# Prompt attention of a hybrid decoder step: transpositions two steps behind the scores, products three steps behind

**Trace summary.** One profiled execution on the slowest core, in us unless ns is written; L12 is line 12 of the kernel. 1 busy time (PEld: TensorE's weight loads), 2 busy tenths in 40 slices (PEclk: granted clock), 3 DMA queues, 4 the chain that ended last, 5 costly groups with the idle time before them and its releaser, 6 DMA issues. The chain is left out here.

```text
span 3814.0 us, 53203 instructions
## 1 busy us (share of the span) xinstructions
PE 3642.3 (95%) x19730; PEld 2811.7 (74%) x19730; DVE 2210.0 (58%) x3476; ACT 1004.5 (26%) x2225; POOL 1734.7 (45%) x1501
## 2 busy tenths in 40 slices
PE   8999999998899999999999889999989999999999
PEld 5777777776678888878868666666667788887887
DVE  4666566666356555576642136666655655556666
ACT  3334443334211111100001025556541111111002
POOL 0121112211136999943421116566533399996442
PEclk9999999999799999999999999999999999999999
DMA  4011111110331221262333300000033212214522
GB/s 157 29 46 40 34 40 29 45 40 23 95 114 45 74 74 56 82 201 84 82 113 74 85 28 14 1 1 2 1 114 97 83 51 69 68 61 133 160 76 85
DMA packets 298385, 258.03 MB, mean 68 GB/s; under 512 B 30362, under 2 KB 274195, under 8 KB 296147
## 3 DMA queue, kind: packets, MB, share of 16 engines
q1 hardware_dynamic: 292484, 248.42, 21.3%
q0 software_dynamic: 2048, 5.25, 0.5%
q10 hardware_dynamic: 3650, 1.64, 0.2%
HBM read 208.25 MB, written 51.08 MB: 68 GB/s over the span
## 5 line engine op out<-in xcount | busy, mean ns | idle before, releaser
L1716 PE MATMUL ps<-xn,work 128*128 128x363 f32 (+1 forms) x1536 | 545.2, 473 | 1.3 <-ACT work L1984 1.1
L387 PE MATMUL ps<-work 128*128 128x272 f32 x1676 | 400.0, 394 | 16.7 <-PEq L1551 7.3
L3389 POOL TENSOR_SCALAR work<-work 128x640 f32<-128x640 f32 (+4 forms) x192 | 314.0, 1644 | 188.8 <-DVE work L3291 188.4
L387 PEld LDWEIGHTS ps<-work 128*128 128x128 f32 x1676 | 318.6, 191 | 87.5 <-issue 21.8
L930 PE MATMUL ps<-work 128*128 128x272 f32 x1360 | 367.2, 392 | 0.0
L930 PE MATMUL ps<-xT,work 128*128 128x272 f32 x1280 | 340.6, 394 | 9.4 <-POOL work L1233 9.4
L1716 PEld LDWEIGHTS ps<-xn,work 128*128 128x128 f32 x1536 | 258.6, 190 | 95.0 <-issue 8.6
L930 PE MATMUL ps<-xn,work 128*128 128x272 f32 x1280 | 319.8, 392 | 0.0
L662 POOL TENSOR_TENSOR xT<-xT,work 128x272 f32<-128x272 f32 x96 | 195.2, 2046 | 238.1 <-DVE work L521 155.1
L930 PEld LDWEIGHTS ps<-work 128*128 128x128 f32 x1360 | 258.4, 190 | 53.3
L2447 POOL TENSOR_TENSOR xT<-xT,consts 128x512 f32<-128x512 f32 x96 | 125.2, 1314 | 377.4 <-DVEq L2269 325.2
(11 more groups left out here) (474 smaller groups left out, 6732.9 us busy)
## 6 DMA issues: line engine op xcount, KB each, us to landing
work<-in_ffn_w_in_dram SPq DMA_DIRECT2D x160, 256.0 KB, 3.3
xn<-in_ffn_w_out_dram SPq DMA_DIRECT2D x46, 704.0 KB, 4.7
work<-in_gdn_w_in_dram SPq DMA_DIRECT2D x32, 512.0 KB, 4.1
work<-in_ffn_w_out_dram SPq DMA_DIRECT2D x18, 704.0 KB, 4.7
ffn_parked_hidden_late<-work SPq DMA_DIRECT2D x20, 544.0 KB, 2.9
work<-ffn_parked_hidden_late SPq DMA_DIRECT2D x2, 5440.0 KB, 23.4
ffn_parked_residual<-xT SPq DMA_DIRECT2D x2, 4352.0 KB, 13.9
work<-in_gdn_w_out_dram SPq DMA_DIRECT2D x32, 256.0 KB, 2.9
```

Source lines behind the costliest of these rows:

```text
L387: mm = pe.matmul(acc(n, a), w[:, k, :], t[:, k, :], start=(first and k == 0), stop=(k == hk - 1), skip_group_check=True)
L1716: mm = pe.matmul(unit_acc(u, m), w[j % 2][:, k, :], c.xn[:, k, o:o + cnt], start=(k == 0), stop=(k == KD - 1))
L3389: ins = pool.tensor_scalar(buf(k, g)[:, 0:n], buf(k, g)[:, 0:n], coef[slot(k)][:, g:g + 1], None, ALU.mult)
```

**Starting point.**

- median of 3 runs: 3814.85 us (3813.1 to 3819.74)
- profiled execution: its time, its span: 3815.72 us, 3814.0 us
- mean granted clock of TensorE: 0.982 of full speed
- busy over the span: TensorE, VectorE, ScalarE, GpSimd: 95%, 58%, 26%, 45%
- first and last scores of the changed stage: 2257.2 us, 2785.8 us
- busy from 2255 to 2790 us (535 us): TensorE, VectorE, ScalarE, GpSimd: 484.07, 332.31, 315.72, 331.24 us

**Task.**

```python
p_c = masked_softmax(s_c, m_c)                      # compressed: 63 keys
o_c = einsum('bghqn,bngd->bqghd', p_c, vc)
p_s = masked_softmax(s_s, m_s)                      # selected blocks
o_s = einsum('bghqk,bgqkd->bqghd', p_s, vs)
p_w = masked_softmax(s_w, m_w)                      # window of 512
o_w = einsum('bghqk,bkgd->bqghd', p_w, v_win)
o = g[..., 0:1] * o_c + g[..., 1:2] * o_s + g[..., 2:3] * o_w
```

**Change tried.** TensorE's transpositions of a step move from three iterations behind its scores to two, and its products from four to three. The copies of VectorE and ScalarE and the output move with them. The scores, maxima, exponentials, coefficients and GpSimd's scalings stay in their iterations.

```diff
@@ tensor
-                for k in range(NK + 4):
+                for k in range(NK + 3):
                     if k < NK:
                         scores(k)
-                    if 4 <= k:
-                        products_of(k - 4)
-                    if 3 <= k < NK + 3:
-                        turns_of(k - 3)
+                    if 3 <= k:
+                        products_of(k - 3)
+                    if 2 <= k < NK + 2:
+                        turns_of(k - 2)
@@ vector
-                for k in range(NK + 3):
+                for k in range(NK + 2):
                     if k < NK:
                         maxima(k)
                     if 1 <= k <= NK:
                         coefficients(k - 1)
-                    if 3 <= k:
-                        keep(k - 3)
+                    if 2 <= k:
+                        keep(k - 2)
@@ scalar
-                for k in range(NK + 4):
+                for k in range(NK + 3):
                     if k < NK:
                         exps(k)
                     if 1 <= k <= NK:
                         scale(k - 1)
-                    if 4 <= k:
-                        output(k - 4)
-                    if 3 <= k < NK + 3:
-                        keep(k - 3)
+                    if 3 <= k:
+                        output(k - 3)
+                    if 2 <= k < NK + 2:
+                        keep(k - 2)
```

**Predicted.** TensorE was taken to set the stage's end. Per head pair, 4.9 us lost against 2.4 us filled gave 2.5 us net, 20 us over eight, taken as 18 us for slack: 3833 us, range 3812 to 3851 us.

**Effect.** The edit cost 1.1% of the run time.

The kernel takes 3858.03 us (median of 4, 3857.23 to 3861.24) against 3817.3 us before, measured again on the same chip: slower, a ratio of 1.0108 with a 95% interval of 1.0095 to 1.012.

What follows compares the result with a forecast made beforehand.

Steps and rivals of the forecast that it cites:

- The waits that were worked out from rows: TensorE's transpositions waiting for GpSimd's scalings: 2.9 us at the longest causal step, 0.9 one block earlier, about 0.9 before a compressed step.
- With 0.2 us elsewhere: TensorE's waits for GpSimd at all other steps: 0.2 us per head pair, making 4.9 us lost per pair.
- The gain: Causal steps' longer transpositions, before the window step's scores, fill about 2.4 of 3.8 us per pair of waits for exponentials.
- Slack found again after the long wait: Allowance in the changed stage for time regained behind the long wait: 20 us of net loss taken as 18 us.
- The other side that the prediction named: GpSimd's lateness absorbed, nearly all exponential waits won: kernel near 3800 us; faster by over 0.2% was given 0.13.

**Why the prediction was wrong.**

The time is 3858.03 us where 3833 was predicted with 3851 as the upper bound. The direction and the mechanism were right: the change makes TensorE wait for GpSimd's scalings. The sum was too small.

**The main cause.** Moving the transpositions from three steps behind the scores to two made TensorE wait 56.7 us for GpSimd's scalings, where it had waited 0.25 us. Its idle time in the stage grew by 35.6 us, most of the 45.6 us by which the span grew. With these scalings cut to 128 columns the changed kernel fell from 3858.03 to 3807.3 us; the same cut did nothing to the kernel before (3816.97 against 3816.38 us). In the profiled executions 37.2 us of the gain is idle time, and the matmuls of the stage took 10.7 us less. The chain is that GpSimd needs a step's coefficients, and VectorE makes them only after the maxima of the next step, so of the two steps left, one is gone before GpSimd starts. In one head pair the exponentials of the longest step were complete at 2684.00 us and its coefficients began at 2687.40. GpSimd was free at 2685.02; an estimate from these rows puts the end of its two scalings, 5.7 us long, near 2691 us if the coefficients had been ready then; TensorE asked at 2690.82. No run moved the coefficients.

**The waits that were worked out from rows.** For the longest causal step of a head pair 2.9 us was predicted and 2.84 measured, for the one before it 0.9 and 0.92, and for the one before a compressed step 0.9 and 1.02. Subtracting the time at which TensorE would ask from the time at which GpSimd ends was right each time.

**The step that failed: "With 0.2 us elsewhere".** The other causal steps were not worked out. In a middle head pair they wait 0.75, 0.28, 0.48 and 0.69 us, 2.2 us in place of 0.2: every causal step from the second block on asks too early. The loss for each pair is 7.0 us and not 4.9, some 17 us over eight. With that the prediction would have said about 3850 us, at the edge of its range; the longer matmuls below lie on top.

**The gain.** The prediction let longer transpositions fill 2.4 us per pair of the waits for exponentials, 19.2 us over eight. These waits did fall by 18.1 us, but that the size fits is luck, since less than half of it is filling: with GpSimd's work cut away they stood at 22.4 us, 8.2 below the 30.6 of before. The other 9.9 us had been covered by the new waits for GpSimd. Nor is the 8.2 us a net gain: with GpSimd's scalings cut to 128 columns in both orders, TensorE's idle time in the stage was 50.6 us in the old order and 49.2 in the new, because other waits grew, those for VectorE's copies and for the compressed steps' scaling by 10.3 us. The new order then took 9.7 us less time (3816.97 to 3807.3), but in the profiled executions this is clock: the stage's matmuls took 484.2 us in place of 492.3, at a mean granted clock of 0.99 in place of 0.97. Why the clock was higher is open.

**"Slack found again after the long wait", 2 us.** No row shows any there. Other waits of TensorE in the stage changed by little, 4.6 us less before the products, early in the head pairs, and 1.8 us more for the compressed steps. Idle time grew by 35.6 us in place of the 20 us of the sum.

**What the prediction left out: the clock.** The same matmuls took 8.0 us more (3642.3 to 3650.3 us busy), with a mean granted clock of 0.978 after 0.982. The 16 transpositions behind a 2.84 us wait took 3.29 us, against 2.00 us before. But not all of the 8.0 us can be a price of these waits: 2.6 us lies in the stage and 6.0 us behind it (978.65 to 984.63 us), in matmuls that the change does not touch. Removing only the long waits made the 16 take 2.07 us and left the busy total at 3650.1 us. Removing nearly all waits for GpSimd shortened the matmuls of the stage to 484.18 us, but those behind it still took 984.5 us. Which gaps bring the low clock about, and why it is lower behind the stage, is open.

The other side that the prediction named, that GpSimd's lateness would be absorbed and the kernel end near 3800 us, did not happen; 3807.3 us is what the new order reaches when GpSimd's work is cut, and part of that is a higher clock.

**What to carry to other kernels.**

A distance in a software pipeline is measured from when the slowest helper gets its input, not from when the step starts; here the coefficients came one step late by VectorE's own order, and a helper with 45% of the span busy, idle just before its late work, still set the end. When a stage is brought closer to its source, work out asked-for time minus ready time for each size of step, the small ones too, since a change of one step touches all of them. Credit for filled waits is to be counted only where the new order does not itself put a wait in the same place. And a gain in time is not yet a gain in waiting: idle and busy time are to be compared apart, stage by stage, before a microsecond is put down to a wait.

**What the runs showed of the hardware.**

The granted clock was not expected to matter. Ten executions of one kernel, the changed one with GpSimd's scalings cut, ran from 3801.2 us at 0.986 to 3814.91 us at 0.980, and of the kernel with only the longest scalings cut, one execution at 0.982 took 3822.01 us where the others, at 0.978 or 0.979, took 3835.29 us or more. Over the changed stage alone the mean granted clock was 0.97 before, 0.96 after the change and 0.99 with all scalings cut after it; with all scalings cut before it, it was 0.97. One execution each was profiled, and executions of one kernel differ, so 0.01 between two of them proves little.

GpSimd's scaling of fp32 by a value for each partition took 2.85 us for 1024 columns and 0.60 us for 128, about 2.5 ns for each further column. The Trainium skill (GPSIMD Engine Reference, 4.1 Engine selection) calls operations with one input "roughly line-rate"; at one column a cycle of the 1.2 GHz of that page 1024 columns would take 0.85 us, an estimate from the page, by which GpSimd would finish the longest step near 2689.6 us, before TensorE asked at 2690.82. The measurement is over three times that, and it decides. The same skill (Perfetto Trace Analysis, GPSIMD Engine Instruction) warns that GpSimd's spans in a profile are unreliable; here the start at 2687.85 us and two recorded durations put the end near 2693.5 us, and TensorE started at 2693.66 us, so these spans could be used.
